# VectorE's order in the dilated attention passes: maxima, scaling, sums and the end of a pass

## The edit

In passes 4 to 6 VectorE calls `maxima` ahead of `scale`; `accumulate` for the unit of an even step is called in the odd step behind it, after that step's maxima; and at step 15 `merge_rows` comes ahead of the second half of `invert` and of `finish`. The last pass keeps its order, and so do the passes before 4. No instruction is added or removed, and the programs of the other engines are the same.

```diff
-                    if p >= 0 and not diff(p) and x - (13 if p == LAST else 14) in (0, 1):
+                    if p >= 0 and not diff(p) and (x in (13, 14) if p == LAST else x == 14):
                         invert(p, 0, x - (13 if p == LAST else 14))
 ...
-                    if p >= 0 and x == (14 if diff(p) else 15):
+                    if p >= 0 and (diff(p) and x == 14 or p == LAST and x == 15):
                         finish(p, 0)
-                    if q < PASSES and x in normed_at(q):
+                    if p < DIFF and q < PASSES and x in normed_at(q):
                         scale(q, normed_at(q)[x])
                     for n, a in pieces(p, x):
                         maxima(n, a)
+                    if p >= DIFF and q < PASSES and x in normed_at(q):
+                        scale(q, normed_at(q)[x])
                     if X is not None and X < base(DIFF):
                         weigh(X)
-                    elif X is not None:
+                    elif X is not None and (p < DIFF or p == LAST):
                         accumulate(X)
+                    elif DIFF <= p < LAST and x % 2 == 1:
+                        accumulate(scored(p, x - 1))
                     if x == 15 and q < PASSES and not diff(q):
                         merge_rows(q)
+                    if x == 15 and DIFF <= p < LAST:
+                        invert(p, 0, 1)
+                        finish(p, 0)
```

## What the kernel has to compute

```python
DIL_PATTERNS = ((128, 1), (512, 4), (2048, 16))

def dilated_branch(q, k, v, slopes, window, dilation):
    ...
    s = jnp.einsum('bnqche,bnkche->bnchqk', qs, kw).astype(jnp.float32) * scale + bias
    s = jnp.where(mask, s, MASK_VALUE)
    m = jnp.max(s, axis=-1, keepdims=True)
    e = jnp.exp(s - m)
    l = jnp.sum(e, axis=-1, keepdims=True)
    o = jnp.einsum('bnchqk,bnkche->bnqche', e.astype(v.dtype), vw)
    ...

def dilated_attention(q, k, v, slopes):
    ...
    w = jax.nn.softmax(jnp.stack(lses, axis=0), axis=0)
    out = jnp.sum(w[..., None] * jnp.stack(outs, axis=0), axis=0)
    return out.astype(q.dtype)
```

## Where the time went without the edit

| | |
|---|---|
| median of 3 runs | 2857.57 us |
| profiled execution | 2857.84 us, span 2856.1 us, granted clock 0.987 |
| TensorE (PE) busy | 2740.0 us (96%) |
| VectorE (DVE) busy | 1703.8 us (60%) |
| ScalarE (ACT) busy | 1043.3 us (37%) |
| GpSimd (POOL) busy | 931.4 us (33%) |
| dilated passes, 2368 to 2655 us | PE busy 69.63 of 72, 67.91 of 70, 68.52 of 70, 69.68 of 75 us |

### One profiled run, no edit

The page is one execution under the profiler, slowest core; times in us unless marked ns, Lnnn a source line. Parts: engine busy times, 40 slices in busy tenths (PEclk is TensorE's granted clock), DMA queues, the critical chain, the costliest instruction groups (busy, mean ns, idle before and its releaser), DMA issues. The chain is left out here.

```text
span 2856.1 us, 39411 instructions
## 1 busy us (share of the span) xinstructions
PE 2740.0 (96%) x15534; PEld 2109.4 (74%) x15534; DVE 1703.8 (60%) x2674; ACT 1043.3 (37%) x1727; POOL 931.4 (33%) x549
## 2 busy tenths in 40 slices
PE   6999999999999899999999999988999999999999
PEld 5979797987878677777776887755666667776777
DVE  5787878786121344444546113676776686677686
ACT  4342434343110133333324002335666654444231
POOL 2232323232565111111112333533322233333465
PEclk9999999999999999999999999999999999999999
DMA  4131423232633111111112323521101101112643
GB/s 169 52 94 67 84 72 83 73 77 102 216 111 115 45 46 49 39 44 53 53 42 104 111 74 125 194 102 44 40 27 44 38 19 56 42 42 92 217 147 108
DMA packets 113751, 236.53 MB, mean 83 GB/s; under 512 B 9120, under 2 KB 52896, under 8 KB 113568
## 3 DMA queue, kind: packets, MB, share of 16 engines
q1 hardware_dynamic: 63312, 172.14, 18.3%
q10 hardware_dynamic: 50256, 61.87, 7.2%
HBM read 189.88 MB, written 44.11 MB: 82 GB/s over the span
## 5 line engine op out<-in xcount | busy, mean ns | idle before, releaser
L80 PE MATMUL psum<-u_h,w_hi 128*128 128x512 f32 (+2 forms) x2624 | 1014.0, 386 | 21.4 <-DVE u_h L2929 6.2
L82 PE MATMUL psum<-u_h,w_lo 128*128 128x512 f32 (+2 forms) x2624 | 965.0, 368 | 0.0
L81 PE MATMUL psum<-u_h,w_hi 128*128 128x512 f32 (+2 forms) x2624 | 962.5, 367 | 0.0
L136 POOL TENSOR_SCALAR w_hi<-w_raw 128x1024 fp32r<-128x1024 f32 x212 | 234.7, 1107 | 1424.9 <-ACTq L1346 515.7
L80 PEld LDWEIGHTS psum<-u_h,w_hi 128*128 128x128 f32 x2624 | 497.7, 190 | 153.5 <-issue 74.9
L81 PEld LDWEIGHTS psum<-u_h,w_hi 128*128 128x128 f32 x2624 | 498.4, 190 | 71.5 <-issue 11.5
L138 POOL TENSOR_TENSOR w_lo<-w_raw,w_hi 128x1024 fp32r<-128x1024 f32 x212 | 545.1, 2571 | 17.7
L82 PEld LDWEIGHTS psum<-u_h,w_lo 128*128 128x128 f32 x2624 | 497.2, 189 | 71.6
L1371 ACT ACTIVATE f_exp<-psum 128x1024 f32<-128x1024 f32 (+5 forms) x104 | 78.8, 775 | 247.5 <-PE psum L1221 110.2
L2589 ACT ACTIVATE a_exp<-a_exp 128x1024 f32<-128x1024 f32 x96 | 101.4, 1056 | 118.9 <-DVE a_exp L2761 61.2
L1465 DVE CUSTOM_DVE_ANT_0 f_junk<-psum,f_decay,f_max 128x512 f32<-128x512 f32 (+2 forms) x96 | 60.3, 665 | 128.7 <-PE psum L1249 102.3
(11 more groups left out here) (431 smaller groups left out, 4424.0 us busy)
## 6 DMA issues: line engine op xcount, KB each, us to landing
w_raw<-in_w_all SPq DMA_DIRECT2D x212, 512.0 KB, 3.5
sums_rows<-s_acs ACTq DMA_DIRECT2D x32, 512.0 KB, 8.6
f_decay<-s_nc SPq DMA_DIRECT2D x16, 520.0 KB, 5.8
s_y<-conv_out ACTq DMA_DIRECT2D x16, 512.0 KB, 2.9
yo_raw<-s_y ACTq DMA_DIRECT2D x8, 1024.0 KB, 9.6
x_tok<-in_x SPq DMA_DIRECT2D x8, 512.0 KB, 8.1
s_xT<-xT SPq DMA_DIRECT2D x8, 512.0 KB, 4.9
s_pssd<-fox_last ACTq DMA_DIRECT2D x16, 256.0 KB, 2.2
```

Source lines behind the costliest of these rows:

```text
L80: nc.tensor.matmul(out, w_hi[:, k], a_hi, start=(k == 0 and first), stop=False)
L81: nc.tensor.matmul(out, w_hi[:, k], a_lo, start=False, stop=False)
L82: return nc.tensor.matmul(out, w_lo[:, k], a_hi, start=False, stop=(k == kk - 1 and final))
L136: self.nc.gpsimd.tensor_scalar(self.hi[:, r], self.raw[:, r], 1.0, 1.0, ALU.mult, ALU.mult).then_inc(self.hi_done, 1)
```

## Expected

TensorE was taken to bound the kernel where the change acts. Winning 2.5 us of waits for maxima and 1.5 us at pass ends, 4.0 us, less 0.7 us of new waits, left 3.3 us: 2854.3 us, range 2850.3 to 2858.3 us.

## Measured

Run time stayed within half a per cent, up by 0.37%.

The changed kernel takes 2868.51 us (median of 14 runs, 2860.24 to 2870.53), the kernel before 2857.86 us on the same chips (14 runs): slower, with a ratio of 1.0037 and a 95% interval of 1.0030 to 1.0044, or 10.6 us.

A forecast was written before the change was run, and what follows sets the result against it.

The forecast's parts named there:

- TensorE bounds these passes: Between 2368 and 2655 us TensorE is busy about 276 of 287 us, so only its idle time can be won.
- nine for the row maxima: TensorE's nine waits for row maxima before next key products, 3.9 us; with maxima first, 2.5 us counted as won.
- three of 0.8 us ahead of the first scores of a pass: TensorE's three pass-boundary waits, 2.3 us; merging the maxima first was to remove them, with 1.5 us counted as won.
- all of its waits there: In the dilated passes TensorE's waits on others were all said to be short, listing 3.9 us and 2.3 us.
- The additions of bias begin later: At a pass's end the addition of bias begins some 1.3 us later, but TensorE has projections until its result is needed.
- the moved sums stand ahead of the next addition of bias: In stretches with slow sums the next maxima will again be late, so 2.5 us of 3.9 count as won.
- 0.7 us for all other new waits: Of the 4.0 us won together, some comes back as new waits, say 0.7 us, leaving 3.3 us.
- slower would need biases so late at every unit: Slower case, chance 0.05: VectorE so late with biases at every unit that TensorE waits for its scores.
- The pass end: Maxima merged ahead of second reciprocal, product and gating: 0.8 us won at each of three boundaries, 1.5 of 2.3 us counted.
- the earlier scores don't hasten this wait: At the last boundary TensorE waits 1.6 us for ScalarE to empty a bank, which earlier scores don't hasten.

## Afterwards

### Why the prediction was wrong

**What was forecast.** I forecast 2854.3 us, 3.3 us faster, and gave slower by over 0.2% a chance of 0.05. The kernel became 10.6 us slower (ratio 1.0037, interval 1.0030 to 1.0044).

**What held.** TensorE bounds these passes, and its waits were all that could be won. The change did remove those I had counted: nine for the row maxima (3.9 us together) and three of 0.8 us ahead of the first scores of a pass. They were not all of its waits there, as I had written: the trace before also has one of 1.1 us for ScalarE in pass 4 and one of 2.2 us for VectorE in the last pass. The additions of bias begin later, by 2.4 us at the end of pass 4 and not by 1.3, and at the ordinary pass ends this cost TensorE nothing.

**The step that failed.** I had seen that the moved sums stand ahead of the next addition of bias and so of the next maxima. For that I took 1.4 us off (2.5 of 3.9 us counted as won), and 0.7 us for all other new waits. I took the sums at the length that they had at their old places, and I had no term for the scaling. In the trace, 9.9 us of new waits came in mid pass, 1.0 us more behind each while TensorE's clock was lower, and 4.7 us at the last boundary. With the 6.2 us that were won, that makes 9.9 + 3.0 + 4.7 - 6.2 = 11.4 us; up to the last boundary the trace of the changed kernel falls back by 10.6 us, and by 1.5 us more in the last pass. I had also written that slower would need biases so late at every unit that TensorE waits for its scores; one late piece of maxima a pass was enough.

**The main cause: the sums of step 6, moved into step 7.** Before, VectorE took these sums (1.4 us) while it would have waited for the first key products anyway. The new order puts them behind the first maxima, ahead of the next addition of bias and the second maxima, and there they take 3.9 us. TensorE's next key products need the space that the second maxima free, and wait 3.3 us, once in each of three passes, 9.9 us in all: the largest part of the loss. The chip bears it out. With scaling ahead of the maxima again and the sums of this one unit taken in their own step, and all else of the change kept, the kernel took 2854.73 us (ratio 0.9999, 0.9990 to 1.0008), with 0.8 us of waits for maxima in all; with those sums moved as well it took 2874.42 us (ratio 1.0072, 1.0059 to 1.0084), with three waits of 4.7 us. Nothing else differs between these two programs; they ran on two chips, each beside the kernel before. The other units' sums can be moved: with the new pass end alone the kernel took 2860.33 us, with these sums moved as well 2854.73 us.

**The sums grow when they are moved.** In step 7 they run beside GpSimd's conversions of the rows that the scaling releases. In the changed kernel the copies took 897 ns on average instead of 401. At 1.4 us the sums would have made a wait of some 0.8 us instead of 3.3, an estimate from the two lengths; so most of that wait is the growth. With scaling ahead of the maxima, where the sums met the conversion of the next weights too and took 6.0 us, a copy of 0.22 us took 2.36 us beside a subtraction of 2.52 us on GpSimd. The Trainium skill, page "SBUF — State Buffer", section "Who interferes with whom", says that copies of VectorE can use a pair of ports that it shares with GpSimd, and that whoever issues first then holds the pair for the whole instruction while the other is blocked. The trace agrees: that copy began 0.24 us behind the subtraction and ended 0.08 us behind it.

**Scaling behind the maxima is no free move either.** With the sums in their own step but scaling still behind the maxima, the kernel took 2865.69 us (ratio 1.0038), though the wait of 3.3 us was gone: ScalarE's copy waits for the scaled rows, the gates and the exponentials follow it, and a wait of 2.6 us came a step later in each pass. The parts don't add up. When the sums are moved, late scaling makes the loss smaller, since it holds GpSimd back: 1.0037 with both moved (sums of 3.9 us), against 1.0072 with scaling first (6.0 us).

**The pass end.** I expected 1.5 us of gain from merging the maxima ahead of the second reciprocal, the product and the gating. Alone it made the kernel 4.7 us slower (2860.33 us, ratio 1.0016, 1.0007 to 1.0025). The three waits of 0.8 us went, but at the boundary to the last pass the product and the gating, now later, ran beside GpSimd's conversion of the projection weights (`w_ple`) and took 1.94 + 4.01 us instead of 0.69 + 1.17; ScalarE's copy waited for them, and TensorE for ScalarE: 6.3 us instead of 1.6. I had written that the earlier scores don't hasten this wait; I had not asked whether the later gating lengthens it. With GpSimd held until after the gating, the two were back at 0.69 + 1.14 us and the wait at 2.5 us, so it is shown that GpSimd's work beside them lengthens them. Its time was 2867.67 us (ratio 1.0047), no gain, because the held conversions then ran beside the sums behind (copies of 1.51 and 2.38 us against 1.06 and 0.22 before) and TensorE waited 2.6 us a few steps on.

**Could the pass end have been the main cause?** No: alone it cost 4.7 us of 10.6. And with only the old pass end put back into the changed kernel, it became slower still (2874.52 us, ratio 1.0068), with the three waits of 3.3 us unchanged and with 2.4 us instead of 0.8 ahead of each pass's first scores, as the moved sums then stand ahead of the merging.

**The clock.** In the stretch of 2 us with the end of a 3.3 us wait the granted clock was still 1.00; in the next two it was 0.67 and 0.50, and then 0.97. Each long wait cost about 1.0 us on top, read from the stretch between that wait and the pass's end. I had no term for it. The kernel before has one such place, which my rows did not show: behind its wait of 2.2 us in the last pass the clock read 0.50 and 0.74, while it stayed at 1.00 behind the wait of 1.6 us at the last boundary. The Trainium skill, page "TensorE: Matmul & The Clock Gate", section "What's actually happening", says that the clock has two levels, 1.2 and 2.4 GHz; the windows of 0.50 and 1.00 agree.

**What stays open.** A kernel with the order that ended level with the one before, but with the old pass end at the last boundary only, was not run. Nor was one that holds GpSimd back in mid pass: that its conversions lengthen the sums there is read from the overlap in the traces, and shown by a run only at the last boundary. The terms above make 0.8 us more than the trace fell back up to the last boundary; where these are is not settled. The 1.5 us of the last pass go with its two new waits of 1.3 and 0.9 us, which the kernel with the new pass end alone has too (1.1 and 0.9 us).

### What to carry to other kernels

Before work on an engine is put behind something else, look at what ended its idle time at the old place: work that filled a wait cost nothing there and can cost its whole length, or more, elsewhere. Small waits seen in many steps can be cured by an order that fits most steps and loses it all in one; go through the order step by step, above all through the step in which most jobs meet, and move only those that pay. Then ask what runs at the new time on the engine that shares memory ports, since a duration read at the old place needn't hold, and what the moved instruction releases on other engines.

### What the runs showed of the hardware that was not expected

- A copy of 128x128 float32 values on VectorE took 0.22 us alone and 2.36 us beside a 2.52 us subtraction on GpSimd; two gating products together took 1.17 us alone and 4.01 us beside GpSimd's conversions.
- After a wait of TensorE of 3.3 us in otherwise dense work, the granted clock in windows of 2 us read 0.67 and 0.50 before it was back at 0.97; the stretch from there to the pass's end took 1.0 us longer than in the kernel before without its waits. A wait of 2.2 us in the kernel before was followed by windows of 0.50 and 0.74, one of 1.6 us by windows of 1.00.
